# A 32-row sample beside a 4096-row prompt: narrow products side by side in TensorE, and the loads and stores around them in a new order

## The diff under test

The sample's products of both layers are written to bank partitions 0, 32, 64 and 96, four in turn for each step of the contraction, so that each has a strip of 32 columns of the array: in layer 0 V, k, u and the attention gate in one call (they were four calls in different places), the two halves of the output product in one; in layer 1 k with v, o with z, and the two halves of the output product. The readers of the results take their rows of the shared bank. In the sample's chunk v's further steps stand ahead of the next steps of the scan, z's behind the norm.

Beside that the list of steps changes. In layer 0 the first rounds issue the normalisation, load and transpose (h, ld, hT) of a row block earlier; the sample's cached values come by one load and a GpSimd copy. In the last round the residuals of row blocks 28 and 29 get places of their own, so four residual loads can be under way instead of two. Layer 1's weights are loaded in slices of one eighth, each with a step of its own in the list, instead of one load for each kind.

```diff
-                    elif kind == "s_tok":
+                    elif kind == "s_tok" and s[1] == "V":
                         q.wait_ge(*S["v_hT"].at("s"))
-                        tok(s, s[1], hTs, NS)
+                        for what in ("V", "k", "u", "ga"):
+                            q.wait_ge(*w_of(what))
+                        need_free(s)
+                        for kc in range(8):
+                            for n, what in enumerate(("V", "k", "u", "ga")):
+                                i = e.matmul(out=bank(s)[32 * n:32 * n + NS, :], lhsT=hTs[:, kc, :], rhs=w0(what)[:, kc, :], start=kc == 0, stop=kc == 7)
+                        i.then_inc(*S["pe_bank"].tick(s))
...
-                        out_proj(s, s[2], lambda kc: mixS[:, kc, :], NS)
+                        q.wait_ge(*w_of("out"))
+                        need_free(s)
+                        for kc in range(8):
+                            for hf in range(2):
+                                i = e.matmul(out=bank(s)[32 * hf:32 * hf + NS, :], lhsT=mixS[:, kc, :], rhs=W[:, 3, kc, hf * 512:(hf + 1) * 512], start=kc == 0, stop=kc == 7)
+                        i.then_inc(*S["pe_out"].tick(s))
...
+                    elif s in (("k", "s", 0), ("o", "s", 0), ("out", "s", 0)):
+                        kinds = {"k": ("k", "v"), "o": ("o", "z"), "out": ("out",)}[kind]
...
+                        for kc in range(8):
+                            x = outT[:, kc, 0:NS] if kind == "out" else hT1("s")[:, kc, 0:NS]
+                            for n in range(2 * len(kinds)):
+                                i = e.matmul(out=ring(s)[32 * n:32 * n + NS, :], lhsT=x, rhs=w1(kinds[n // 2])[:, kc, n % 2 * 512:(n % 2 + 1) * 512],
+                                             start=kc == 0, stop=kc == 7)
                         i.then_inc(*S["pe_bank"].tick(s))
...
+        if c == "s":
+            move = [("o", c, 1), ("z", c, 0), ("z", c, 1), ("v", c, 0), ("v", c, 1)] + [("cin", i) for i in range(5)]
+            seq = [x for x in seq if x not in move]
...
+            behind(("o", c, 0), ("o", c, 1))
+            behind(("hc", CHUNKS[n - 1], 1), ("z", c, 0), ("z", c, 1))
+            behind(("upd", CHUNKS[n - 1], 3), ("v", c, 0), ("v", c, 1))
+            behind(out[1], ("cin", 0), ("cin", 1))
+            behind(out[2], ("cin", 2), ("cin", 3), ("cin", 4))
...
-            items += gp[1:2] + [("call", ("wo", 2), ("wo", 3))] + gp[2:] + [("call", ("sq", 11))]
+            items += gp[1:2] + [("call", ("wo", 2), ("wo", 3))] + gp[2:] + [("call", ("sq", 11), ("h", 10), ("ld", 12), ("hT", 10))]
...
         if r == 1:
-            items += nxt["V"][:2] + [("out", "s", 0), ("out", "s", 1)]
+            items += nxt["V"][:2] + [("call", ("h", 11), ("ld", 13), ("hT", 11)), ("out", "s", 0)]
...
+            def staged(g):
+                return g in (4 * NMT - 4, 4 * NMT - 3)
+
+            def x_res(g, nt=128):
+                if staged(g):
+                    n = g - (4 * NMT - 4)
+                    return hTx[:, 4 * n:4 * n + 4, :].rearrange("p k t -> p (k t)").bitcast(F32)
+                return xq[0:nt, side(g), :]
...
-                        e.dma_start(out=w1(what), in_=w1b[:, W1_KINDS.index(what)]).then_inc(*S["d_w1" + what].tick(0))
+                        e.dma_start(out=w1(what)[:, s[2], :], in_=w1b[:, W1_KINDS.index(what), s[2], :]).then_inc(*S["d_w1" + ("w" if what == "v" and s[2] < 4 else what)].tick(s[2]))
```

More of the change, by code:

```diff
@@ L172, in passed @@
             x[0] -= 1
-        for x in [x for x in later if x[0] <= 0]:
-            later.remove(x)
-            order.append((0, x[1]))
+        due = [x for x in later if x[0] <= 0]
+        norm_next = pending and pending[0][2] == 4 and all(x[1][0] != "y" for x in due)
+        for x in due:
+            if not (norm_next and x[1][0] == "post"):
+                later.remove(x)
+                order.append((0, x[1]))
     def dense(item):
@@ L206, in dense @@
         elif kind == "out":
-            after(1, "y", *item[1:])
-            if item[2] == 1:
+            if item[1] == "s":
+                step("out", "s", 1)
+                after(1, "y", "s", 0)
+                after(1, "y", "s", 1)
+            else:
+                after(1, "y", *item[1:])
+            if item[2] == 1 or item[1] == "s":
                 after(2, "post", item[1])
@@ L256, in round_items @@
                 if x[0] in ("ga", "out") or x == kq[0]:
-                    items += [next(ws), next(ws)] if x == kq[0] or x[0] == "out" and x[1] == 4 * r - 1 else [next(ws)]
+                    items += [next(ws) for i in range(scaled[n])]
+                    n += 1
+                    if 5 <= n <= 12:
+                        items.append(next(wl))
+                    if n in (5, 6):
+                        items += xqs[n - 3]
             items += list(ws)
@@ L332, in plan @@
     dense(("V", 0, 0))
-    first(2, 6)
+    step("sq", 2)
+    step("sq", 3)
+    step("h", 2)
+    step("ld", 6)
+    turned(2)
     dense(("V", 0, 1))
-    first(3, 7)
-    step("consts")
     step("sq", 4)
-    step("h", 4)
+    step("h", 3)
+    step("ld", 7)
+    turned(3)
     dense(("V", 0, 2))
     step("sq", 5)
+    step("h", 4)
+    dense(("V", 0, 3))
     step("h", 5)
-    dense(("V", 0, 3))
     banks.ring(("s_hT",))
     step("s_hT")
-    dense(("s_tok", "V"))
     turned(4)
@@ L370, in plan @@
         dense(("k", 1, c))
+    for c in range(4):
+        dense(("q", 0, c))
     step("e4")
     step("s_bias")
-    for c in range(4):
-        dense(("q", 0, c))
     step("wu", "u")
@@ L381, in plan @@
     dense(("s_feat", "u"))
-    dense(("s_tok", "ut"))
+    dense(("s_tok", "V"))
+    step("s_tok", "kt")
+    step("s_tok", "ut")
+    step("s_tok", "ga")
+    after(1, "s_gate", ("s_tok", "ga"))
     step("sums", 0)
@@ L445, in plan @@
                     next(second)
-                order.append((1, ("ws", "v", 2 * j + item[2])))
+                if j in (1, 2):
+                    order.append((1, ("ws", "v", 2 + 2 * j + item[2])))
+                elif j == 3:
+                    step("wl", "v", 2 * item[2])
+                    step("wl", "v", 2 * item[2] + 1)
     while later:
         passed()
-    step("wl", "out")
     for _ in second:
@@ L472, in tile_chunks, with s1_base @@
     return ["s"] if r == "s" else list(range(4 * r, 4 * r + 4))
+def s1_base(key):
+    if key[1:2] != ("s",):
+        return key
+    return {"k": ("k", "s", 0), "v": ("k", "s", 0), "o": ("o", "s", 0), "z": ("o", "s", 0), "out": ("out", "s", 0)}.get(key[0], key)
 DENSE = ("q", "gate", "k", "v", "o", "z", "out")
@@ L493, in put @@
         kind = s[0]
-        if kind in DENSE or kind in ("ctr", "cin", "S", "gT"):
+        beside = s1_base(s) != s
+        if (kind in DENSE or kind in ("ctr", "cin", "S", "gT")) and not beside:
             banks.ring(s, layer=1)
@@ L500, in put @@
         order.append((1, s))
-        if kind in DENSE:
+        if kind in DENSE and not beside:
             passed()
@@ L546, in chunk @@
         if c == "s":
-            seq += [("cin", 3), ("cin", 4)]
+            seq += [("cin", i) for i in range(5)]
         seq += gates("gm")
@@ L594, in l1_order @@
     yield
-    for s in (("k", 0, 0), ("k", 0, 1)):
+    for s in (("k", 0, 0), ("k", 0, 1), ("q", 0, 0), ("q", 0, 1)):
         put(s)
@@ L612, in l1_order @@
     yield
-    for s in (("gs", 0), ("gc", 0), ("gm", 0), ("ge", 0)):
-        put(s)
-        yield
+    put(("gate", 0))
+    put(("g1", 0))
+    yield
+    put(("gs", 0))
+    yield
+    put(("gc", 0))
+    put(("gm", 0))
+    yield
+    put(("ge", 0))
+    yield
     put(("gd", 0))
@@ L621, in l1_order, with wl @@
     yield
-    prepare(4)
[L623 to L626, removed]
+    def wl(*kcs):
+        order.extend((0, ("wl", "out", kc)) for kc in kcs)
+    put(("o", 0, 0))
+    put(("ws", "v", 0))
+    put(("ws", "v", 1))
+    put(("z", 0, 0))
+    wl(0, 1)
+    put(("S", 0))
+    prepare(4)
+    put(("o", 0, 1))
+    put(("ws", "v", 2))
+    put(("ws", "v", 3))
+    wl(2, 3)
+    put(("z", 0, 1))
+    wl(4, 5)
     put(("v", 0, 0))
@@ L858, in w_of, with s_base, s_rows, rows @@
                 return S["d_wout"].at(3) if kind == "out" else S["v_w"].at(kind)
+            def s_base(key):
+                return ("s_tok", "V") if key[0] == "s_tok" else ("out", "s", 0) if key[:2] == ("out", "s") else key
+            def s_rows(key):
+                i = ("V", "kt", "ut", "ga").index(key[1]) if key[0] == "s_tok" else key[2]
+                return bank(s_base(key))[32 * i:32 * i + NS, :]
+            def rows(key, nt):
+                return s_rows(key) if nt == NS else bank(key)[0:nt, :]
             def ring3(key, n):
[L861 removed]
+                return rows(key, n).rearrange("p (n x) -> p n x", n=8)
             def acc(n, i0, i1):
@@ L1488, in step @@
                         e.dma_start(out=ckb, in_=ck.rearrange("(b p) f -> p b f", p=128)).then_inc(*S["d_ck"].tick(0))
-                        for blk in range(4):
```

(33 more changed lines are left out.)

162 lines of the change are left out of this document (95 added, 67 removed), and 2 rows, old and new, of the table LOADS.

## The program it belongs to

```python
def even_mixer(h, w_in, w_mix, scale, table, w_out, pool_hist=None, k_hist=None, v_hist=None):   # layer 0
    proj = h @ w_in                                   # 1024 -> 3072
    u, q, k, v, g_pool, g_att = jnp.split(proj, ...)  # 512 each
    ...
    # prompt: pooling over u; band attention, 8 heads of 64, a 64-frame chunk and the 8 before
    # sample: the same with cache_pool, cache_k, cache_v (512 rows) ahead
    mixed = jnp.concatenate([pool_out * jax.nn.silu(g_pool),
                             att.reshape(B, L, A) * jax.nn.silu(g_att)], axis=-1)
    return mixed @ w_out, new_pool, new_k, new_v      # 1024 -> 1024

def odd_mixer(h, w_in, b_gate, gain, w_out, state=None):                                          # layer 1
    proj = h @ w_in
    q, k, v, o, z, gates = jnp.split(proj, [W, 2 * W, 3 * W, 4 * W, 5 * W], axis=-1)   # W = 1024
    ...
    # prompt: a scan over chunks (mlstm_chunk) that carries C, n, m; sample: one chunk from a given state
    hn = (hc - mu) * lax.rsqrt(var + LN_EPS)
    out = (hn * jax.nn.sigmoid(o) * jax.nn.silu(z)).astype(h.dtype)
    return out @ w_out, C, n, m

for layer in range(DEPTH):
    ...
    xp = xp + rmsnorm(yp, norm_post[layer])
    xs = xs + rmsnorm(ys, norm_post[layer])
```

## The kernel as it stood

| | |
|---|---|
| time, median of 3 runs | 1524.51 us (1523.76 to 1750.73) |
| profiled execution: time, span of the slowest core | 1519.95 us, 1518.4 us |
| span of the 8 cores | 1509.8 to 1518.4 us |
| TensorE busy | 1422.5 us, 94% |
| VectorE busy | 924.3 us, 61% |
| ScalarE busy | 826.9 us, 54% |
| GpSimd busy | 294.0 us, 19% |
| mean granted TensorE clock, slowest core | 0.983 |
| chain that ended last | TensorE 80%, DMA 6%, VectorE 4%, issue 4%, ScalarE 3%, GpSimd 2% |

### One profiled run, no edit

One profiled execution on the slowest core, in us unless ns is written; L12 is line 12 of the kernel. 1 busy time (PEld: TensorE's weight loads), 2 busy tenths in 40 slices (PEclk: granted clock), 3 DMA queues, 4 the chain that ended last, 5 costly groups with the idle time before them and its releaser, 6 DMA issues.

```text
span 1518.4 us, 32371 instructions; the slowest of 8 cores (1509.8 to 1518.4 us)
## 1 busy us (share of the span) xinstructions
PE 1422.5 (94%) x10207; PEld 762.8 (50%) x10207; DVE 924.3 (61%) x2132; ACT 826.9 (54%) x1431; POOL 294.0 (19%) x551
## 2 busy tenths in 40 slices
PE   4999699999999999788999999999999999999995
PEld 2444244444444444344565656565655555554552
DVE  2456365655655556665666666657566666666664
ACT  4355365657565657455554645555556555454442
POOL 3133132414142303120111111111111111110101
PEclk9999899999999999898999999999999999999998
DMA  9937648494866567754544434352534233431223
GB/s 207 185 58 116 139 96 193 91 210 83 202 108 164 110 186 231 234 166 116 114 91 98 100 95 93 105 112 78 112 84 105 74 100 85 91 100 57 65 64 112
DMA packets 202296, 183.32 MB, mean 121 GB/s; under 512 B 156365, under 2 KB 167909, under 8 KB 201362
## 3 DMA queue, kind: packets, MB, share of 16 engines
q1 hardware_dynamic: 181986, 146.44, 37.8%
q0 software_dynamic: 20144, 34.81, 13.7%
HBM read 128.82 MB, written 50.79 MB: 118 GB/s over the span
## 4 chain that ended last, share of the span: by engine, by line
PE 80%; DMA 6%; DVE 4%; issue 4%; ACT 3%; POOL 2%; SPq 1%; DVEq 0%; ACTq 0%; POOLq 0%
PE pD L1750 29%; PE pD L876 13%; PE pD L1760 8%; PE pD L884 8%; PE pD L1729 5%; PE pD L891 4%; PE pS L939 3%; PE pN L1805 2%; DMA W<-h 2%; PE pN L953 2%; PE pS L1792 2%; DMA xr<-x1d 1%; DMA W<-w0in 1%; ACT ex L1119 1%; PE pD L1740 1%
## 5 line engine op out<-in xcount | busy, mean ns | idle before, releaser
L1750 PE MATMUL pD<-W,hTa 128*128 128x512 bf16 x1152 | 270.3, 384 | 6.3 <-DVE mixedT L1331 3.2
L1750 PE MATMUL pD<-W,hTb 128*128 128x512 bf16 (+1 forms) x960 | 222.6, 381 | 0.0
L876 PE MATMUL pD<-W 128*128 128x512 bf16 x896 | 207.5, 382 | 3.6 <-DVE W L1283 3.1
L1347 DVE TENSOR_TENSOR ex<-ex,E 128x512 bf16<-128x512 bf16 (+2 forms) x156 | 83.5, 536 | 163.2 <-ACT ex L1119 163.1
L1750 PEld LDWEIGHTS pD<-W,hTa 128*128 128x128 bf16 x1152 | 112.0, 99 | 130.3 <-issue 14.5
L1119 ACT ACTIVATE ex<-pS 128x1024 bf16<-128x1024 f32 (+3 forms) x156 | 154.2, 988 | 36.2 <-PE pS L939 33.6
L1750 PEld LDWEIGHTS pD<-W,hTb 128*128 128x128 bf16 (+1 forms) x960 | 91.7, 98 | 101.7 <-issue 3.8
L876 PEld LDWEIGHTS pD<-W 128*128 128x128 bf16 x896 | 84.1, 98 | 105.6 <-issue 15.6
L2132 DVE SCALAR_TENSOR_TENSOR Cf<-Cf,gsb,pN 128x257 f32<-128x257 f32 x256 | 112.2, 479 | 39.4 <-PE pN L1805 37.7
L884 PE MATMUL pD<-W 128*128 128x512 bf16 x480 | 115.2, 390 | 18.3 <-DMA W<-h 13.2
L2188 POOL TENSOR_TENSOR ln<-ln,nhalf 128x2 f32<-128x2 f32 (+1 forms) x66 | 47.0, 712 | 424.8 <-DVE ln L2110 424.8
(11 more groups left out here) (209 smaller groups left out, 2307.9 us busy)
## 6 DMA issues: line engine op xcount, KB each, us to landing
xq<-xp SPq DMA_DIRECT2D x32, 512.0 KB, 5.0
x1d<-xq SPq DMA_DIRECT2D x32, 512.0 KB, 4.8
xr<-x1d SPq DMA_DIRECT2D x32, 512.0 KB, 4.5
xq<-x1d SPq DMA_DIRECT2D x32, 512.0 KB, 4.8
yp<-xq SPq DMA_DIRECT2D x32, 512.0 KB, 2.6
xr<-xp SPq DMA_DIRECT2D x30, 512.0 KB, 6.4
w1b<-w1in POOLq DMA_DIRECT2D x48, 256.0 KB, 5.5
W<-w1b POOLq DMA_DIRECT2D x6, 2048.0 KB, 10.8
```

What stands on the lines that cost most here:

```text
L876: i = e.matmul(out=out, lhsT=w[:, kc, c * 128:(c + 1) * 128], rhs=rhs[:, kc, :], start=kc == 0, stop=kc == 7)
L1347: e.tensor_tensor(out=x, in0=x, in1=t, op=ALU.mult).then_inc(*S["v_PT"].tick(s[1:]))
L1750: i = e.matmul(out=ring(s)[0:nt, :], lhsT=hT1(c)[:, kc, 0:nt], rhs=w[:, kc, :], start=kc == 0, stop=kc == 7)
```

## On the chip

Over 20 runs of each, the changed kernel takes 1526.55 us (median; 1521.65 to 1544.59) and the kernel before 1521.42 us.

A forecast was written before the change was run, and what follows sets the result against it. The prediction took TensorE, 94% busy, as the bound. Its terms, 17 + 14 + 12 = 43 us, taken from 1524.5 us gave 1482, rounded up to 1485 us, with a range of 1468 to 1501 us.

The forecast's parts named there:

- The sample's products side by side: Sample's products in both layers: 40 steps instead of 128 matmuls, strips at nearly full rate, 17 us less.
- a product taken off it counts in full: Whole kernel: TensorE, 94% busy, is the bound, so work removed from it shortens the time by its whole duration.
- The wait for the transpose: Layer 0's token product waiting for W<-h, 13.2 us: earlier transposes save 11 us, plus 3 us of clock.
- the 3 us of its rounding: Final sum: 1482 us rounded up to 1485 us for waits that the new order makes.
- The passage: Between the layers: four residual tiles and sliced weight loads save 10 of 22 idle us, plus 2 us of clock.
- The way to the other side: Strips run serially, small weight loads hold up GpSimd, passage loses 15 us; only the transpose gain remains: about 1526 us.

The follow-up runs named there:

- a part with a ratio of 0.9931: Changed kernel with the layer passage and layer 1's sample chunk put back, keeping layer 0's first rounds and packed products: 1513.85 us, ratio 0.9931 to the kernel before.

## Review

### Why the prediction was wrong

The forecast was 1485 us, from a sum of 43 us less than the 1524.5 us before. Measured was 1526.55 us against 1521.42, a ratio of 1.0047. The main cause: the change gains 13 us in the first rounds of layer 0, and its new order at the passage between the layers takes 10 of them back, above all by loading layer 1's weights in 48 slices. With one load each for k, q, o, z and out in place of 40 slices, and nothing else altered, the passage (from the start of layer 0's last round to the scan's second chunk, mean of the cores) fell from 125.9 to 118.5 us (116.3 before) and the ratio to the kernel before was 0.9961 in place of 1.0047; with the whole passage put back these were 115.8 us and 0.9962. The packed products of layer 1, which by the same share should have given 11 us, gave nothing.

**The sample's products side by side, said to give 17 us.** The work was sized rightly, on the low side (19 us, of which 2 were taken off again): the 128 narrow products held TensorE 31.6 us and hold it 11.0 us now; the four strips run at once at the full rate (layer 0's 32 products: 7.6 to 1.9 us). This is what the Trainium skill, "TensorEngine Tiling (Array Packing)", section Performance Considerations, says of a stationary operand of 32 columns: fourfold tiling. The trace agrees with its number, 4.0. The step that failed is "a product taken off it counts in full". It was read from the whole span (TensorE 94% busy) and not from the sample's chunk of layer 1, in which or right behind which 80 of these products stand. There TensorE idled little because the products covered VectorE's steps. With them packed it waited for VectorE 10.2 us where it waits 1.9 with the products one after another (both with the passage put back); in the changed kernel its granted clock fell to between 0.52 and 0.83 in stretches of 10 us, and the stretch of that chunk and the two prompt chunks ahead of it took 84.6 us; with the products one after another, each in its own bank at its old place, it took 80.7. The kernel with them put back had a ratio of 1.0028, which the measurement does not tell from 1.0047. Pairs in place of fours, at the old places, halved the work and left the ratio at 1.0053. The Trainium skill, "TensorEngine Tiling (Array Packing)", section PSUM Bottleneck, has a caution that fits: tiling speeds up TensorE but not the reading of its results. The trace agrees: 7.0 of the 10.2 us are waits for VectorE's steps that read the products' banks, the rest for its steps of the scan.

**The wait for the transpose, said to give 14 us.** The mechanism was right: the 12.7 us wait is gone, and TensorE's busy time in 100 to 200 us rose from 82.4 to 95.1 us at a clock of 0.98 in place of 0.93. With layer 0's packing (its 11.4 of the 31.6 us, so 6 of the 17) the first rounds should have given 20 us; up to the 121st of the 480 score products, early in the third round, they gave 13.3. Part of the rest is paid ahead of the first score product, which comes 4.4 us later than before: in the new order of the start TensorE waits 7.0 us for the scaled weights of u, which stand on VectorE behind a step that waits 13.7 us for ScalarE, and 3.4 us for the sample's gate; its waits for the first weights are as before (4.6 us, 5.1 before), and one of 3.1 us for k's is gone. The forecast had no term for them beyond the 3 us of its rounding. In the rest of layer 0 another 4.4 us are lost; 2.6 of them also with the passage and layer 1's sample products put back. What makes them was not tried, and kernels with the same steps there differ by as much (342.2 to 346.6 us).

**The passage, said to give 12 us.** This is the large miss: 10 of the 22 idle us and 2 us of the clock were to go. The passage took 116.3 us and takes 125.9; TensorE's idle time in it rose from 23.0 to 28.1 us, and in 590 to 700 us its granted clock fell from 0.91 to 0.88. The step that failed is that finer loads take waits out. The forecast took waits off because loads had more places and finer steps, and did not ask which engine would now wait for them. VectorE scales the weights, in order, between steps of the softmax and of the scan. On the slowest core it is held up 11.0 us at three such steps (6.5 us as the mean of the cores), which the kernel before has none of, and TensorE waits behind it: up to 2.8 us for ex, the softmax's exponentials, and up to 5.6 us for Cf, the scan's running state. The wait for Cf is not new in itself: the kernel before has 6.9 us of it in the passage as the mean of the cores, the changed kernel 5.2, and the one with whole loads 1.9. GpSimd issues a kind's slices in several batches; q's last left at 582.2 us and landed at 593.3, after VectorE had come to it at 588. As one load q's weights left at 573.5 us. With whole loads VectorE's waits fell to 1.9 us (0.2 as the mean) and the passage to 118.5 us. The time fell by more than that, 12.6 us in the mean span, of which 1.9 lie behind the last product, where GpSimd's closing drain instruction took 1.13 us in place of 3.98; that part is not won in the passage, and its cause is open. The Trainium skill, "DMA: Bandwidth & Descriptors", section Bandwidth, advises to gather transfers to 1 MiB and more; the slices have 256 KB, and the trace agrees: 6.8 us from issue to landing for one of them and 10.8 us for a whole load of 2 MB (medians), so an eighth of the bytes costs well over half of the time. Whether the late last slice or the 35 more issues on GpSimd matter more was not tried. The second wait that the new order made, 7.7 us for the transpose of the attention's output (mixedT<-att), comes from moving layer 1's first products ahead. Moving them back removed that wait, but the passage fell only to 121.9 us, and the ratio was 1.0028: other waits stood behind it. With whole loads it stayed at 8.4 us, and the passage still fell by 7.4.

**The way to the other side** had strips that run one after another, and small loads that hold up GpSimd and turn the passage's gain into a loss of 15 us; it gave 1526 us. The time came out to within a microsecond of that by luck. The strips run at once, the passage lost 9.6 us, and the loads held up VectorE, by their late landing, where the forecast had GpSimd. What took the place of the first half is that layer 1's packed products are off the path where they stand.

**The sum**, by stretches of the profiled executions: -13.3 us to the 121st score product, +4.4 in the rest of layer 0, +9.6 in the passage, +1.6 in the scan, +2.4 in the sample's chunk and -0.1 to the end make +4.6 us as the mean of the cores in one execution of each. The slowest core's span grew by 6.3 us (1518.4 to 1524.7), and the ratio of 1.0047 is 7 us.

### What to carry to other kernels

Read what a product is worth from the stage in which it stands: where it covers the work of another engine, packing it can leave waiting in its place (here 11.5 us of idle time in the chunk where there were 2.6), and the clock may fall with it. Ask also which engine empties the bank of a packed group, and when. Before a load is cut into slices, find the in-order engine that uses the last of them, and the time at which it comes to it; a finer load that is issued later is a later load. Put back each part of a compound change by itself: here a part with a ratio of 0.9931 was hidden in a change with one of 1.0047.

### What the runs showed of the hardware

Four column strips of 32 run at the full rate of one product each: 32 products of 512 columns took 1.9 us, as long as 8 such narrow products one after another. The next product started 1.84 us after the first of them, and 1.83 us after the first of 8 narrow ones in the kernel before (1.73 behind 8 of the full width), so that going in and out of four strips showed no cost of its own. Less work went with slower work: with layer 1's sample products packed, a group of 8 full products behind the gaps took 3.57 us in place of 1.89, and the chunk was 4 us longer than with those products one after another. A load's time from issue to landing shrank far less than its size: 10.8 us for 2 MB in the passage of the kernel before, 6.8 us for 256 KB in the changed one's (medians).
